# Groups of 512-column fp32r matmuls in place of twelve bf16 fillers ahead of the routing's wait

## The edit

The twelve `keep_warm` matmuls ahead of the wait for `r_chosen` (bf16, 384 columns) are replaced by eight groups of eight fp32r matmuls of 512 columns, with one `keep_warm` matmul behind each group, and then four float32 matmuls of 512 columns. The groups differ in where their stationary and moving operands lie, and one in the banks it writes (2 and 3 in turn). Their results are not read. The six fillers ahead of `r_rank` stay.

```diff
--- before.py
+++ after.py
@@ -1659,7 +1659,36 @@
             for t in range(TT):
                 ins = pe.transpose(ps[:, 1, t * NE:(t + 1) * NE], lgT[:, t * P:(t + 1) * P], ident[0:NE, 0:NE])
             ins.then_inc(r_logit, 1)
-            keep_warm(12)
+            act_flat = act_lo[:, :, :].rearrange("p a t -> p (a t)")
+
+            def fill(weights, moved, banks_used=(3, 3)):
+
+                for i in range(8):
+                    w = weights(i % 7)
+                    pe.matmul(ps[0:w.shape[-1], banks_used[i % 2], :], w, act_flat[:, moved + i % 3 * UC:moved + i % 3 * UC + UC],
+                              start=True, stop=True, skip_group_check=True)
+
+            def shifted(j):
+                return lambda k: act_hi[:, k, j:j + P]
+            fill(shifted(0), 0)
+            keep_warm(1)
+            fill(shifted(32), 0)
+            keep_warm(1)
+            fill(shifted(96), 0)
+            keep_warm(1)
+            fill(shifted(0), 32)
+            keep_warm(1)
+            fill(shifted(96), 96)
+            keep_warm(1)
+            fill(lambda k: xs_hi[:, k, :], 0)
+            keep_warm(1)
+            fill(lambda k: act_hi[:, k, 0:96], 0)
+            keep_warm(1)
+            fill(shifted(0), 0, (2, 3))
+            keep_warm(1)
+            for i in range(4):
+                pe.matmul(ps[:, 3, :], hn[:, 0, i * P:(i + 1) * P], hn[:, 1, 0:UC], start=True, stop=True,
+                          skip_group_check=True)
             pe.wait_ge(r_chosen, 1)
 
             for t in range(TT):
```

## What the kernel has to compute

```python
def moe_swiglu(h, w_router, w1, w3, w2):
    logits = (h @ w_router).astype(jnp.float32)
    top_vals, top_idx = lax.top_k(logits, TOP_K)
    top_w = jax.nn.softmax(top_vals, axis=-1)
    gate = jnp.sum(jax.nn.one_hot(top_idx, N_EXPERTS, dtype=jnp.float32) * top_w[..., None], axis=-2)
    out = jnp.zeros_like(h)
    for e in range(N_EXPERTS):
        out = out + gate[..., e:e + 1] * swiglu(h, w1[e], w3[e], w2[e])
    return out

def reference(x, ...):
    for l in range(DEPTH):
        h = rms_norm(x, g_mix[l])
        x = x + hybrid_mixer(h, ...)
        h = rms_norm(x, g_ffn[l])
        x = x + (swiglu(h, ...) if l % 2 == 0 else moe_swiglu(h, ...))
    return rms_norm(x, g_final)
```

## The kernel as it stood

| | before |
|---|---|
| time, median of 2 runs | 1600.96 us |
| profiled execution: its time | 1600.77 us |
| profiled execution: its span | 1599.1 us |
| TensorE matmuls (PE) busy | 1553.5 us, 97% |
| VectorE (DVE) busy | 1122.4 us, 70% |
| ScalarE (ACT) busy | 918.4 us, 57% |
| PE in the chain that ended last | 92% |
| PE busy in 900 to 1590 us | 681.95 of 690 us |
| mean granted TensorE clock | 0.993 |

### Profiler output for the unedited kernel

The page is one execution under the profiler, slowest core; times in us unless marked ns, Lnnn a source line. Parts: engine busy times, 40 slices in busy tenths (PEclk is TensorE's granted clock), DMA queues, the critical chain, the costliest instruction groups (busy, mean ns, idle before and its releaser), DMA issues.

```text
span 1599.1 us, 22876 instructions
## 1 busy us (share of the span) xinstructions
PE 1553.5 (97%) x8974; PEld 1337.9 (84%) x8974; DVE 1122.4 (70%) x995; ACT 918.4 (57%) x855; POOL 42.2 (3%) x67
## 2 busy tenths in 40 slices
PE   7999999899999999998899999999999999999996
PEld 7889998899989889997688788887888878888784
DVE  5546465544446455565688888888889888888885
ACT  5554433433335545344476676766767677767673
POOL 4000000000001000001000000000000000000000
PEclk9999999999999999999999999999999999999998
DMA  7543443655354434335687978969789697897981
GB/s 315 182 157 139 152 158 145 224 182 185 133 194 172 163 132 158 133 133 238 264 339 285 393 297 355 389 259 404 296 347 394 255 405 294 344 399 288 371 311 54
DMA packets 56381, 401.28 MB, mean 251 GB/s; under 512 B 6736, under 2 KB 6832, under 8 KB 8064
## 3 DMA queue, kind: packets, MB, share of 16 engines
q1 hardware_dynamic: 54864, 397.43, 64.3%
q0 software_dynamic: 1456, 2.99, 0.5%
HBM read 399.29 MB, written 1.05 MB: 250 GB/s over the span
## 4 chain that ended last, share of the span: by engine, by line
PE 92%; DVE 5%; issue 1%; ACT 1%; DMA 0%; POOL 0%; POOLq 0%; DVEq 0%; ACTq 0%
PE ps L1372 28%; PE ps L1374 28%; PE ps L1373 28%; DVE w_lo L1170 3%; PE ps L1710 2%; PE ps L1703 1%; PE ps L1475 1%; DVE xres L1212 1%; PE ps L1500 1%; PE ps L1476 1%; DVE hn L869 0%; DMA merged<-in_gain 0%; PE ps L1486 0%; PE ps L1630 0%; PE ps L1723 0%
## 5 line engine op out<-in xcount | busy, mean ns | idle before, releaser
L1170 DVE TENSOR_TENSOR w_lo<-raw,w_hi 128x2048 fp32r<-128x2048 f32 x261 | 596.8, 2291 | 98.4 <-ACT w_hi L736 96.1
L736 ACT CAST w_hi<-raw 128x2048 fp32r<-128x2048 f32 x260 | 497.3, 1913 | 224.1 <-PE ps L1374 224.1
L1372 PE MATMUL ps<-act_hi,w_hi 128*128 128x256 f32 x1120 | 319.6, 285 | 2.1 <-DVE act_lo L877 2.1
L1374 PE MATMUL ps<-act_hi,w_lo 128*128 128x256 f32 x1120 | 317.5, 284 | 0.0
L1373 PE MATMUL ps<-act_lo,w_hi 128*128 128x256 f32 x1120 | 317.5, 284 | 0.0
L1372 PE MATMUL ps<-w_hi,xs_hi 128*128 128x512 f32 x708 | 286.5, 405 | 3.0 <-DVE w_lo L1170 3.0
L886 DVE TENSOR_TENSOR w_lo<-raw,w_hi 128x2048 fp32r<-128x2048 f32 x80 | 182.7, 2291 | 144.0 <-ACT w_hi L550 143.9
L1374 PE MATMUL ps<-w_hi,xs_lo 128*128 128x512 f32 x708 | 279.4, 395 | 0.0
L1373 PE MATMUL ps<-w_lo,xs_hi 128*128 128x512 f32 x708 | 279.4, 395 | 0.0
L550 ACT CAST w_hi<-raw 128x2048 fp32r<-128x2048 f32 x80 | 152.3, 1908 | 164.3 <-PE ps L1374 161.6
L1372 PEld LDWEIGHTS ps<-act_hi,w_hi 128*128 128x128 f32 x1120 | 215.4, 192 | 5.6 <-issue 2.7
(11 more groups left out here) (291 smaller groups left out, 1788.3 us busy)
## 6 DMA issues: line engine op xcount, KB each, us to landing
raw<-in_moe_gu SPq DMA_DIRECT2D x174, 1024.0 KB, 6.7
raw<-in_moe_w SPq DMA_DIRECT2D x88, 1024.0 KB, 6.2
raw<-in_mix_w SPq DMA_DIRECT2D x80, 1024.0 KB, 4.9
raw<-in_dense_gu SPq DMA_DIRECT2D x22, 1024.0 KB, 4.8
raw<-in_dense_w SPq DMA_DIRECT2D x11, 1024.0 KB, 4.8
merged<-in_gain POOLq DMA_DIRECT2D x5, 512.0 KB, 4.7
early_raw<-in_moe_gu SPq DMA_DIRECT2D x2, 1024.0 KB, 4.8
xres<-in_x SPq DMA_DIRECT2D x2, 512.0 KB, 4.0
```

The lines of the kernel that those rows point to most:

```text
L736: act.copy(w_hi[:, slot, :], src).then_inc(e_hi[t], 1)
L1170: dve.tensor_tensor(w_lo[:, slot, :], raw[:, 3 * t + fs, :] if src is None else src, f32(w_hi[:, slot, :]), ALU.subtract).then_inc(e_lo[t], 1)
L1372: pe.matmul(o, a_hi, b_hi, start=start, stop=False, skip_group_check=True)
L1374: return pe.matmul(o, a_lo, b_hi, start=False, stop=stop, skip_group_check=True)
```

## Measured

The edit cost 1.1% of the run time.

| | before | after |
|---|---|---|
| time, median of 2 runs | 1600.96 us | 1617.96 us (1617.82 to 1618.11) |
| span of the profiled execution | 1599.1 us | 1616.0 us |
| PE busy | 1553.5 us | 1570.8 us |
| DVE busy | 1122.4 us | 1122.4 us |
| ACT busy | 918.4 us | 918.4 us |

The kernel became 17.0 us slower; the ratio is 1.0106, with a 95% interval of 1.0063 to 1.0150. VectorE and ScalarE have the same busy time as before, and PE has 17.3 us more.

The account below looks back on a forecast made before the run. TensorE was taken to bound the kernel behind the 2.5 us slot. Fillers of 14.9, 1.3 and 1.8 us, together 18.0 us, delay the counting matmuls by 15.5 us: 1600.96 + 15.5 = 1616.5 us, range 1613.5 to 1619.5 us.

Parts of the forecast that it names:

- the old fillers were free: Before the wait for `chosen`: the twelve old fillers cost the end nothing, since TensorE idled 0.40 us after them.
- TensorE bounds the kernel behind it: Behind the 2.5 us slot: TensorE is busy for 681.95 of the 690 us from 900 to 1590.
- The pace of the fp32r fillers: In the eight new groups: 64 fp32r matmuls of 512 columns at 0.232 us each need 14.9 us.
- The four float32 matmuls: Last of the new fillers: four of 512 columns need about 1.8 us, from the gather's 0.12 us per 128 columns.
- Nothing catches up: Behind the counting matmuls: all 15.5 us reach the end, as no engine can run ahead in the added time.
- Addresses did not matter: In the new fillers: operands at other addresses should change nothing in the pace.
- The chance of 0.04 for over 2% slower: In the fillers: clock falls to 1.2 GHz, they take 36 us, delay 33.5 us, time about 1634.5 us; chance 0.04.
- the groups with their bf16 fillers: Ahead of the float32 matmuls: 14.9 us for 64 fp32r fillers plus 1.3 us for eight bf16 fillers.

## Review

### Why the prediction was right, and which of its terms was mis-sized

The main cause of the 17.0 us is the length of the new fillers on TensorE. They take 19.77 us ahead of the wait for `r_chosen`, which VectorE had ended after 2.5 us in the kernel before. TensorE's counting matmuls (of `chosen` with `tri`, behind that wait) stand after them in the order of the program, and all that follows hangs on these. From the first filler to the counting matmuls it became 17.25 us longer, and the kernel 17.0 us slower. Three more kernels show it. With only the first group of eight fp32r fillers and one bf16 filler, which fit into the wait, the time was 1601.12 us beside 1601.21 us for the kernel before on the same chip. With all groups but without the four float32 matmuls it was 1614.78 us. With the old bf16 fillers and the four float32 matmuls behind them it was 1603.82 us.

**Where the bound lies.** The prediction held that the old fillers were free, that the slot (from the first filler to the counting matmuls) was 2.5 us long, and that TensorE bounds the kernel behind it. That was right. The trace of the kernel before shows TensorE idle for 0.40 us until `chosen` came; the kernel with one group of the new kind left 0.24 us of idle time there and showed no difference in time.

**The pace of the fp32r fillers.** The prediction took 0.232 us for one of 512 columns, from the expert products, and 0.16 us for a bf16 one of 384, together 16.2 us. The changed kernel took 16.33 us, from 761.33 to 777.66. The Trainium skill, "TensorE: Matmul & The Clock Gate", section "Back-to-back issue gap", gives N / 2.4 + 2.5 ns for an isolated matmul at full clock, and says that at 512 columns a stream of weight loads and matmuls runs faster than that. An estimate from this formula is 162.5 ns for a bf16 filler, and the trace agrees (0.163 us); for an fp32r one the estimate is 215.8 ns, and the trace shows 0.232 us in such a stream, slower and not faster, so here the measurement decides.

**The four float32 matmuls: this term failed.** The prediction gave them 1.8 us; they took 3.44 us, from 777.66 to 781.10, and 3.43 us with the old fillers ahead of them. The price came from the gather of tokens behind the routing, whose float32 matmuls of 128 columns stand in the trace of the kernel before as one row, x32 and 3.81 us. The failed step was to read "x32" as 32 matmuls. The program has 16 there (8 blocks of channels by 2 of tokens), and the trace has two records for each float32 matmul. 3.81 us for 16 is 0.24 us each, not 0.12, and four times as wide makes 0.95 us. From starts alone, 765.67 for the gather and 769.23 for the product behind it, it is 0.22 us each and 0.89 us at four times the width. Measured were 0.86 us. The Trainium skill, "FP8 and Floating Point Precision", section "TensorE Precision Notes", says that true FP32 takes four passes through the array. The trace shows 0.86 us against 0.232 us for fp32r at the same 512 columns, 3.7 times, which is near four in the time, though it has two records and not four.

**Nothing catches up.** The prediction said that all of the delay reaches the end, since VectorE's ranks and ScalarE's next cast both hang on TensorE. Right: VectorE was idle for 17.63 us until the counting matmuls, ScalarE's next cast of weights came 17.04 us later than before (its cast of the gathered tokens ahead of that waited 19.27 us for TensorE instead of 2.04), and the stretch from the counting matmuls to the end took 834.90 us against 835.03 us.

**Addresses did not matter.** The prediction said that operands at other addresses change nothing in the pace. With all 64 fp32r fillers reading the same tile and the same columns and writing one bank, the slot was 19.70 us long against 19.77 us. That kernel's median, 1618.96 us (4 runs), was 1.0 us above the 1617.96 us of the change, and the times alone decide nothing here (interval 1615.8 to 1621.2 us). Its profiled execution came to the slot 1.09 us later; 1.02 us of that was there before the router logits began, in code that is the same in both, after an earlier product ran at a granted clock of 0.50 from 286 to 290 us where the changed kernel had 1.00.

**The clock.** The chance of 0.04 for over 2% slower stood for a fall to 1.2 GHz in the fillers. The granted clock was 1.00 in every window from 761 to 780 us.

**The sum.** 15.5 us were forecast and 17.0 us measured; 1617.96 us lies inside the range of 1613.5 to 1619.5 us. Of the 1.5 us missing, 1.6 us is the float32 term and 0.1 us the groups with their bf16 fillers. The fillers began 0.2 us earlier in the profiled execution, a difference between executions, which takes that much back. The term that was half its size did not carry the time out of the range because it is a small one: 1.8 us in a sum of 18.0 us.

### What to carry to other kernels

Fillers ahead of a wait are free up to the length of that wait and cost one for one behind it when their engine bounds the rest; so size them in microseconds, at the pace read from the starts of like matmuls, by the slot in the timeline (here 2.5 us). Before a count in the trace is divided into a time, compare it with the loops of the program: a float32 matmul stood there as two records, and that halved a term of the sum. Where the wait may end at different moments, compare lengths between two events of the same execution rather than absolute times.

### What was not expected of the hardware

A float32 matmul of 512 columns took 0.86 us, in two records whose starts lie 0.43 us apart, where the fp32r one took 0.232 us. An fp32r matmul of 512 columns is also slower than its columns at the rate of the bf16 fillers: 384 columns in 0.163 us would make 0.217 us for 512, and 0.232 us were measured.

The moment at which the granted clock rises in the router's logits, under the same code, differs from one execution to the next. In the window from 759 to 761 us it was 0.72 in the kernel before, 0.79 in the changed one, 1.00 in the one without the four float32 fillers and 0.50 in the one with all fp32r fillers at one place. In each of these four executions TensorE was busy for 1.79 of the 2 us from 755 to 757. From the first matmul of the logits to the transposes behind them it took 5.45, 5.38, 4.26 and 5.45 us in these four.

The same holds at an earlier place: in 288 to 290 us it was 1.00, 1.00, 0.50 and 0.51 in these four. The spread of the times of one kernel goes with it in the main. In the ten executions with one group of fillers, the mean granted clock and the time were 0.989 and 1604.54 us in the slowest and 0.994 and 1599.90 us in the fastest. That the clock makes most of this spread was read from these executions and not tested by a change.
